# Two changes of place on ScalarE in the forgetting-attention turns of a two-layer mixer kernel

**Profile.** One profiled execution on the slowest core, in us unless ns is written; L12 is line 12 of the kernel. 1 busy time (PEld: TensorE's weight loads), 2 busy tenths in 40 slices (PEclk: granted clock), 3 DMA queues, 4 the chain that ended last, 5 costly groups with the idle time before them and its releaser, 6 DMA issues.

```text
span 1822.3 us, 23588 instructions
## 1 busy us (share of the span) xinstructions
PE 1810.3 (99%) x8517; PEld 1500.1 (82%) x8517; DVE 908.7 (50%) x1616; ACT 759.3 (42%) x1228; POOL 786.2 (43%) x378
## 2 busy tenths in 40 slices
PE   9999999999999999999999999999999999999998
PEld 6888888888888777888888888888888878888887
DVE  5246566454110565554259999856333564444202
ACT  5344444443333565544343234257222564444213
POOL 3444444443444333443444543353444454444442
PEclk9999999999999999999999999999999999999999
DMA  6333333323333323332333433322333333333232
GB/s 175 101 93 82 93 82 92 111 82 104 93 93 115 93 81 93 100 98 81 104 93 92 119 82 89 75 81 70 99 100 88 93 93 93 92 99 108 95 103 93
DMA packets 285895, 174.06 MB, mean 96 GB/s; under 512 B 14816, under 2 KB 271352, under 8 KB 285808
## 3 DMA queue, kind: packets, MB, share of 16 engines
q1 hardware_dynamic: 275264, 164.70, 31.4%
q0 software_dynamic: 2496, 8.07, 1.4%
q10 hardware_dynamic: 8048, 0.12, 0.2%
HBM read 170.68 MB, written 2.19 MB: 95 GB/s over the span
## 4 chain that ended last, share of the span: by engine, by line
PE 97%; DVE 1%; DMA 1%; ACT 1%; issue 0%; POOL 0%; DVEq 0%; ACTq 0%; SPq 0%; POOLq 0%
PE proj L2162 23%; PE proj L2164 23%; PE proj L2163 23%; PE A L2463 1%; PE A L2465 1%; PE A L2464 1%; PE A L2777 1%; PE A L2776 1%; PE A L2775 1%; PE A L2303 1%; PE A L2401 1%; PE PV L2401 1%; PE proj L2465 1%; PE proj L2464 1%; PE proj L2463 1%; PE A L2393 1%
## 5 line engine op out<-in xcount | busy, mean ns | idle before, releaser
L597 POOL TENSOR_TENSOR wlo<-wraw,whi 128x1024 fp32r<-128x1024 f32 (+1 forms) x304 | 721.6, 2377 | 971.1 <-ACT whi L748 965.9
L748 ACT ACTIVATE whi<-wraw 128x1024 fp32r<-128x1024 f32 (+1 forms) x303 | 317.6, 1050 | 633.6 <-DMA wraw<-w_in 166.6
L2162 PE MATMUL proj<-Hh,whi 128*128 128x512 f32 x1432 | 566.0, 395 | 0.9 <-DVE qm_low L1600 0.5
L2164 PE MATMUL proj<-Hh,wlo 128*128 128x512 f32 x1432 | 558.3, 390 | 0.0
L2163 PE MATMUL proj<-Hl,whi 128*128 128x512 f32 x1432 | 557.8, 390 | 0.0
L2164 PEld LDWEIGHTS proj<-Hh,wlo 128*128 128x128 f32 x1432 | 268.8, 188 | 57.0
L2162 PEld LDWEIGHTS proj<-Hh,whi 128*128 128x128 f32 x1432 | 269.0, 188 | 56.7 <-issue 1.2
L2163 PEld LDWEIGHTS proj<-Hl,whi 128*128 128x128 f32 x1432 | 269.2, 188 | 54.6 <-issue 0.7
L1795 DVE SCALAR_TENSOR_TENSOR A<-cin,dwT,A 128x512 f32<-128x512 f32 x232 | 175.0, 754 | 6.8
L2162 PE MATMUL proj<-Oh,whi 128*128 128x512 f32 x256 | 99.8, 390 | 0.0
L2163 PE MATMUL proj<-Ol,whi 128*128 128x512 f32 x256 | 99.6, 389 | 0.0
(11 more groups left out here) (533 smaller groups left out, 2966.2 us busy)
## 6 DMA issues: line engine op xcount, KB each, us to landing
wraw<-w_in SPq DMA_DIRECT2D x68, 512.0 KB, 3.8
wraw<-fox_w_in SPq DMA_DIRECT2D x56, 512.0 KB, 3.8
wraw<-ret_w_in SPq DMA_DIRECT2D x44, 512.0 KB, 3.8
wraw<-w_up SPq DMA_DIRECT2D x44, 512.0 KB, 3.8
wraw<-w_out SPq DMA_DIRECT2D x40, 512.0 KB, 4.0
wraw<-w_down SPq DMA_DIRECT2D x22, 512.0 KB, 3.5
wraw<-w_mem_kv SPq DMA_DIRECT2D x16, 512.0 KB, 3.9
wraw<-conv_pw_w SPq DMA_DIRECT2D x8, 512.0 KB, 3.9
```

The costliest lines, as they stand in the source:

```text
L597: pool.tensor_tensor(wlo[s][:, 0:r, :], wraw[s][:, 0:r, :], whi[s][:, 0:r, :].bitcast(F32), ALU.subtract).then_inc(w_lo, 1)
L748: f(whi[s][:, 0:r, :], wraw[s][:, 0:r, :], ACT.Copy).then_inc(w_hi, 1)
L2162: mm(dst, whi[s][:, c, :], xh, start=(first and c == 0), stop=False)
L2164: ins = mm(dst, wlo[s][:, c, :], xh, start=False, stop=(last and c == chunks - 1))
```

**Timings so far.**

| | us |
|---|---|
| median of three runs | 1826.12 |
| the runs | 1824.96, 1826.12, 1826.28 |
| the profiled execution, its own time | 1824.0 |
| span of the profile, first to last instruction | 1822.3 |
| TensorE busy in the span | 1810.3 |
| VectorE, ScalarE, GpSimd busy | 908.7, 759.3, 786.2 |
| the eleven forgetting turns, 103.98 to 337.08 us | 233.10 |

**Task.**

```python
def fox_attention(q, k, v, f_logit, b_f):
    ...
    log_f = jax.nn.log_sigmoid(f_logit.astype(jnp.float32) + b_f.astype(jnp.float32))
    c = jnp.cumsum(log_f, axis=1).transpose(0, 2, 1)
    ...
    s = jnp.einsum('bhqd,bhkd->bhqk', qi, k).astype(jnp.float32) * scale
    s = s + ci[..., None] - c[:, :, None, :]
    mask = key_pos[None, :] <= qpos[:, None]
    s = jnp.where(mask[None, None], s, NEG)
    p = jax.nn.softmax(s, axis=-1).astype(v.dtype)
    return jnp.einsum('bhqk,bhkd->bhqd', p, v)
```

**Modification.** In each of the eleven forgetting turns ScalarE's list is written in another order. The four exponentials now stand ahead of the split of the next turn's first block, and the split of the next turn's second block stands ahead of the copies of the turned probabilities. No instruction is added or removed, and the lists of TensorE, VectorE, GpSimd and SyncE are the same as before.

```diff
@@ -868,11 +868,11 @@
                 if name == "fox":
+                    exps(u - 1, FOXW, FOXAT)
                     split(name, i, 0, i)
-                    exps(u - 1, FOXW, FOXAT)
                     high_of(i, 0)
+                    split(name, i, 1, i)
                     copy_probsT(u - 1, before)
-                    split(name, i, 1, i)
                     high_of(i, 1)
```

**Estimate beforehand.** TensorE, busy throughout the forgetting turns, was taken to bound the kernel. Both moves cost 0, so 0 + 0 on the median of the runs gave 1826.1 us, with a range of 1824.8 to 1829.1.

**Effect.** The kernel needs nearly the same time, 0.19% more.

| | before | after |
|---|---|---|
| median of 19 runs, us | 1823.96 | 1827.90 |
| lowest to highest, us | 1823.18 to 1826.28 | 1826.71 to 1828.93 |
| span of the profile, us | 1822.3 | 1825.7 |
| the eleven forgetting turns in the profile, us | 233.10 | 237.23 |

The changed kernel is slower: the ratio is 1.0019 with a 95% interval of 1.0013 to 1.0025, some 3.9 us. The median of before, with more runs, lies 2.2 us under the one that the prediction had. So the time after is near the one forecast, but the forecast of no change is not what happened.

The account below looks back on a forecast made before the run.

Parts of the forecast that it names:

- What bounds the kernel: In the forgetting turns TensorE is busy throughout and never waits; the eleven make 233.10 us.
- covers: Time by which results precede TensorE in turn 3: 0.64 us at the transposes, 2.88 us at the weighing.
- The second move: Second split ahead of the copies on ScalarE: copies 1.2 us later, cover 1.7 us at the weighing, cost 0.
- the trial that it saw in turns 4 and 5: Exponentials began 5.84 and 5.01 us into these turns, both lasting 21.20 us; claim: an earlier softmax buys nothing.
- The instants of the first move: With exponentials ahead of the first split, turn 3's exponentials start 1.42 us earlier, the split ends 1.74 us later; gain 0.
- The dead heat: After the first exponential, VectorE's last scaling starts at 3.34 us and GpSimd's subtraction at 3.33 us.
- The unknown term: VectorE's scalings and GpSimd's subtraction overlap: scaling goes through, GpSimd waits about half a microsecond, cost taken as 0.
- the one row at 0.05 us: Layer norm: VectorE starting 0.05 us after GpSimd lasts an undisturbed 0.68 us, GpSimd stretched to 2.99 from 2.40 us.
- Rival A: GpSimd holds VectorE's last scaling, delaying TensorE's transposes: 4.4 us in all; chance 0.04, another 0.04 for some turns.
- Rival B: A late second load holds the copies and TensorE waits at the weighing: 4.4 us, 1830.5 us; chance 0.02.
- The 13.9 us: Instant in a turn: copies on ScalarE starting after it would show the forecast wrong.
- The baseline: Median of the unchanged kernel's runs, 1826.1 us, used for the forecast; the profiled execution took 1824.0 us.

Follow-up runs that it names:

- the second move alone: Against the kernel before, only the second split goes ahead of the copies, exponentials staying behind the first split: ratio to before 0.9999.
- the pauses: Changed kernel plus one or two one-column ScalarE instructions between exponentials and first split: ratio to before 0.9998 with one, 0.9999 with two.
- the pause: Changed kernel plus one one-column ScalarE instruction between exponentials and first split: ratio to before 0.9998.
- two copies: Changed kernel plus two one-column VectorE copies ahead of the four scalings of a forgetting turn: ratio 1.0026, eleven turns 238.04 us.
- the opposite order: Changed kernel with the four scalings of the forgetting turns reversed, 512 wide first and 128 wide last: ratio 1.0017.
- the halves: Changed kernel with GpSimd's subtraction for the next turn's first block cut into two instructions of half the size: ratio 0.9998.

**Why the prediction was wrong.**

**What bounds the kernel.** Right. The covers that it read stand: transposes due 9.98 us into a turn, weighing at 16.54. The second move and the earlier exponentials as such cost nothing, as the second move alone and the pauses show. But the trial that it saw in turns 4 and 5 of the kernel before was none of this change: there the first split came earlier with the exponentials, and GpSimd's subtraction started 0.17 us behind the first exponential in both turns. It showed the cover and could not show what happens when the two drift apart.

**The instants of the first move.** Right to a tenth of a microsecond, and the distances between them to a few hundredths. In turn 3 of the changed kernel the exponentials start 4.14 us into the turn (forecast 4.05), the scalings 2.54 us behind them (2.52), GpSimd 0.78 us behind the scalings (0.81), the last scaling 0.79 (0.82). The dead heat was one. What stands behind the held scaling came later than forecast: the copies 12.98 us into turn 3 (12.4), the end of the low parts 15.30 (14.9), still ahead of TensorE's weighing at 16.82.

**The unknown term.** This is the step that failed. The prediction took 0 for it, from the one row at 0.05 us, in which a VectorE instruction started behind GpSimd's recorded start and went through. With the recorded starts 0.02 us apart the heat was lost in each of the eleven turns. The widest scaling lasted 2.64 to 2.68 us instead of 0.48, TensorE came to the transposes 10.15 to 10.26 us into the turns (11.35 in the first) instead of 9.98, and the turns lost 4.13 us where the sum had 0.

Why that row did not carry over is open. In both cases VectorE was still in the instruction before when GpSimd came: the layer norm's had 0.13 us left (1256.49 against the end of L1913 at 1255.94 + 0.68), the 384 wide scaling of turn 5 had 0.10. The kind of that instruction does not settle it either. Seven microseconds earlier in the same trace GpSimd comes in the midst of a two-tensor instruction of VectorE (L1904), waits for it, and gets in ahead of the next one of the same kind, which then lasts 2.89 us:

```profile
1248.89 1.31 DVE L1904 SCALAR_TENSOR_TENSOR C<-squares,C 128x512 f32<-128x512 f32 x1
...
1249.60 2.86 POOL L597 TENSOR_TENSOR wlo<-wraw,whi 128x1024 fp32r<-128x1024 f32 x1
...
1250.12 2.89 DVE L1904 SCALAR_TENSOR_TENSOR C<-squares,C 128x512 f32<-128x512 f32 x1
```

So the trace of the kernel before held both outcomes, and one row was no ground for the value 0. The Trainium skill ("SBUF — State Buffer", section "SBUF: two separate sides") says that of such a pair whoever starts first has the shared ports for the whole instruction. For the last scaling the traces agree even at hundredths of recorded starts: GpSimd at 197.87 and the scaling at 197.89, and with the pause 154.25 and 154.17, name the winner. For an instruction that follows another without a break the recorded start is not enough: the layer norm's L1913 and, with the pause, the gate (154.57, GpSimd 154.25) went through although GpSimd's recorded start is the earlier one. The prediction had set the row against the rule and chose the row.

**Rival A.** It is what happened, with its place and nearly its size. Forecast: 1.4 us in turn 1 and 3.0 in the ten others, 4.4 us. Measured: 22.62 - 21.21 = 1.41 and 237.23 - 22.62 - 211.89 = 2.72, 4.13 us. Of the 0.27 us of an ordinary turn some 0.2 are the wait, and 0.06 to 0.08 come after it: the ten transposes take 1.31 us instead of 1.25 when they start from a wait. A chance of 0.04 for this case in all turns was far too small: with two starts computed to be 0.01 us apart and a price known on one side, about even chances would have fitted what was known.

**Rival B** did not show. The slowest second landing of the second-move kernel brought the copies to 13.6 us and the end of the low parts to 15.9, 0.6 us before TensorE's 16.54. The 13.9 us from which the prediction says that it would cost is too early by its own numbers: 16.54 - 2.39 = 14.15.

**The baseline.** The forecast's median of three runs was 2.2 us above that of nineteen. The absolute time was therefore missed by less than the change, and that it lies between 1824.8 and 1829.1 is luck. From the median of nineteen the same sum gives 1824.0, and 1827.9 was measured.

**What to carry to other kernels.**

When an instruction is moved on one engine, follow what it releases on the others, and lay the new instants against every instruction there that it can hold up, as GpSimd's subtraction does VectorE's scaling here; a chain with 2 us of cover can still lose when it is held for 2.2. Where two forecast starts lie closer together than the forecast is good for (0.01 us against 0.09 us here), don't forecast the winner: move one of them, here by one place in the order, or cut the longer instruction so that its hold fits under the cover. And read the length of a turn rather than the busy share, since here 2.4 of the 4.1 us by which the turns grew were booked as TensorE's busy time.

**What the runs showed of the hardware that was not expected.**

- A shift of 0.09 us on GpSimd decides about 2.2 us of holding, in eleven turns of eleven, and not at random.
- Between two scalings on VectorE a waiting GpSimd gets in, stretched by at most 0.16 us (not at all in the changed kernel, 0.07 us with two copies, 0.15 with the opposite order). Between two two-tensor instructions both outcomes are in the trace of the kernel before (1249.60 and 1256.49). Between a scaling and the two-tensor gate it went both ways: with the pause the gate kept GpSimd out (3.25 us), with the halves GpSimd got in first and the gate took 1.77 us. What decides such a hand-over is not settled by these runs.
- When GpSimd has to wait, its recorded length grows by what VectorE still has to do when it comes, less about 0.15 us: 1.00 us left and 0.85 of stretch in turn 3 with one pause, 0.91 and 0.77 with two, 0.60 and 0.46 at 1249.60. That fits a wait at its start: a recorded start of GpSimd is then not the moment from which it holds VectorE up.
- The same rule of hundredths works for the other side. In turns 1 to 10 of the changed kernel the copy of the head's output (L1566), which starts 0.25 to 0.34 us behind GpSimd, lasts 2.3 to 2.4 us. In turn 11 it starts 0.04 us ahead of GpSimd and goes through, and GpSimd is stretched. The rows are those of VectorE and of GpSimd:

```profile
338.78 0.43 DVE L1566 CAST Oh<-ob 128x512 fp32r<-128x512 f32 x1
...
338.82 2.62 POOL L597 TENSOR_TENSOR wlo<-wraw,whi 128x1024 fp32r<-128x1024 f32 x1 [2.81 <-ACT whi L748]
```
